# A trunk of retention, convolution and gated MLP on eight cores: q and k projected once, their halves exchanged by ScalarE, and the work around them reordered

## The diff under test

The weights of q and k are stored and projected once, 256 columns each, into two neighbouring banks. VectorE multiplies them by the cosine; then ScalarE copies them to SBUF in four copies of 32 partitions, each to the partitions of the other half of its head (`exchange`); VectorE multiplies these by the sine and adds. The exchange waits for the cosine of the same block, and the two banks are free when it ends. The second 512 tokens of k and q are projected within the first chunk of the retention. k comes first in the ring, then q and the first Conformer block. At the start GpSimd computes the first roots between its weight loads, which no longer wait for x, and the constants come after x but for the identity. The taps of the convolution (`cf_taps`, four VectorE operations) are made after chunk 2 and no longer ahead of the retention.

```diff
-    blocks = [("q", 8, 512), ("k", 8, 512), ("v", 8, 512), ("g", 8, 512)]
-    blocks += [("cf%d" % j, 8, 256) for j in range(4)]
+    blocks = [("k", 8, 256), ("q", 8, 256), ("cf0", 8, 256), ("v", 8, 512), ("g", 8, 512)]
+    blocks += [("cf%d" % j, 8, 256) for j in range(1, 4)]
...
-    T1, T2 = [place(40 + 2 * i, [512], F32) for i in range(2)], [place(44 + 2 * i, [512], F32) for i in range(2)]
+
+    T1, PQ = [place(40 + 4 * i, [2, 512], F32) for i in range(2)], [place(8 + 4 * i, [2, 512], F32) for i in range(2)]
...
-            def late_transposes(s, sub, lag):
-                for t in range(8 - lag, 8):
-                    transposes(s, sub, t)
-
-            def qk(s):
-                for pt in range(2):
-                    for which in ("q", "k"):
-                        W = ring(s, which)
-                        block_ready(s, which)
-                        ht_ready(s, "m", pt * 4 + 3)
-                        for c in range(2):
-                            for half in range(2):
-                                key = (s, which, pt, c, half)
-                                b, free = banks.take(("qk",) + key, qk_dve, key)
-                                pe.wait_ge(*free)
-                                for kc in range(8):
-                                    t = pe.e.matmul(PS[:, b, :], lhsT=W[:, kc, half * 256 + c * 128:half * 256 + (c + 1) * 128],
-                                                    rhs=HT[:, kc, pt * 512:(pt + 1) * 512], start=kc == 0, stop=kc == 7)
-                                t.then_inc(qk_mm.h, qk_mm.inc(key))
-                        if pt == 1:
-                            qk_mm.note(("block", block_no[(s, which)]))
-                    if pt == 0:
-                        late_transposes(s, "m", LAG["f"])
-
-            def ret_front(s, i):
-                l, hf = s % 2, s // 2
-                n = hf * 8 + i
+            def qk(s, which, pt):
+                W = ring(s, which)
+                block_ready(s, which)
+                ht_ready(s, "m", pt * 4 + 3)
+                key = (s, which, pt)
+                b, free = banks.take(("qk",) + key, qk_act, key, 2)
+                for f in free:
+                    pe.wait_ge(*f)
+                for c in range(2):
+                    for kc in range(8):
+                        t = pe.e.matmul(PS[:, b + c, :], lhsT=W[:, kc, c * 128:(c + 1) * 128],
+                                        rhs=HT[:, kc, pt * 512:(pt + 1) * 512], start=kc == 0, stop=kc == 7)
+                t.then_inc(qk_mm.h, qk_mm.inc(key))
+                if pt == 1:
+                    qk_mm.note(("block", block_no[(s, which)]))
+
+            def ret_vg(s, i):
...
+            def ret_scores(s, i):
+                tok = slice(i * 128, (i + 1) * 128)
+                k = (s, i)
...
-                pe.wait_ge(qk_dve, (s, "rope", "k", i // 4, 1))
+                pe.wait_ge(qk_dve, (s, "rope", "k", i // 4))
...
+                pe.wait_ge(qk_dve, (s, "rope", "q", i // 4))
...
-                    ret_front(s, i)
-                    if i < 7:
+                    ret_vg(s, i)
+                    if i == 0:
+                        cf_front(s, 0, 1)
+                        qk(s, "k", 1)
+                    ret_scores(s, i)
+                    if i == 0:
+                        qk(s, "q", 1)
+                    elif i < 7:
...
-            for t in range(8 - LAG["f"]):
+            for t in range(4):
                 transposes(0, "m", t)
             for s in range(NS):
-                qk(s)
+                qk(s, "k", 0)
+                transposes(s, "m", 6 if s > 0 else 4)
+                qk(s, "q", 0)
+                for t in range(7 if s > 0 else 5, 8):
+                    transposes(s, "m", t)
                 ret(s)
...
-                    for t in range(8 - lag, 8):
-                        evict((s, sub, t))
+                    if sub == "f":
+                        for t in range(8 - lag, 8):
+                            evict((s, sub, t))
+
+            def exchange(s, which, pt):
+
+                key = (s, which, pt)
+                w = 0 if which == "k" else 1
+                b = banks.at[("qk",) + key]
+                act.wait_ge(qk_dve, key + (0,))
+                if pt == 1:
+                    act.wait_ge(qk_dve, (s, "rope", which, 0))
+                for r in range(4):
+                    a = act.e.activation(out=PQ[w][(r ^ 1) * 32:(r ^ 1) * 32 + 32], in_=PS[r * 32:(r + 1) * 32, b:b + 2, :], func=AF.Copy)
+                a.then_inc(qk_act.h, qk_act.inc(key))
...
             for t in range(8):
                 square_x((0, "m", t))
-                if t >= 1:
+                if 1 <= t <= 4:
                     evict((0, "m", t - 1))
-            evict((0, "m", 7))
-            act.wait_ge(pv_in, "pv")
             for s in range(NS):
+                evict((s, "m", 6 if s > 0 else 4))
+                exchange(s, "k", 0)
+                for t in range(7 if s > 0 else 5, 8):
+                    evict((s, "m", t))
+                exchange(s, "q", 0)
+                if s == 0:
+                    act.wait_ge(pv_in, "pv")
                 cf_front(s, 0, 0)
                 for i in range(8):
                     ret_front(s, i)
+                    if i == 0:
+                        cf_front(s, 0, 1)
+                        exchange(s, "k", 1)
+                        exchange(s, "q", 1)
                     if i >= 1:
                         ret_norm(s, i - 1)
-                    if i < 7:
+                    if 1 <= i < 7:
                         cf_front(s, (i + 1) // 2, (i + 1) % 2)
-                    else:
+                    elif i == 7:
                         cf_conv(s, 0)
...
-            def qk(s):
-                for pt in range(2):
-                    dve.wait_ge(rope_in[pt], s)
-                    rp = ROPE[pt]
-                    for which in ("q", "k"):
-                        dst = QT if which == "q" else KT
-                        for c in range(2):
-                            key = (s, which, pt, c)
-                            dve.wait_ge(qk_mm, key + (0,))
-                            dve.e.tensor_tensor(out=T1[c], in0=bank(("qk",) + key + (0,)), in1=rp[:, 0, :], op=ALU.mult
-                                                ).then_inc(qk_dve.h, qk_dve.inc(key + (0,)))
-                            dve.wait_ge(qk_mm, key + (1,))
-                            dve.e.tensor_tensor(out=T2[c], in0=bank(("qk",) + key + (1,)), in1=rp[:, 1, :], op=ALU.mult
-                                                ).then_inc(qk_dve.h, qk_dve.inc(key + (1,)))
-                            dve.wait_ge(qk_dve, key + (1,))
-                            dve.e.tensor_tensor(out=dst[:, c, pt * 512:(pt + 1) * 512], in0=T1[c], in1=T2[c], op=ALU.add
-                                                ).then_inc(qk_dve.h, qk_dve.inc((s, "rope", which, pt, c)))
-                            if which == "q":
-                                dve.wait_ge(qk_dve, (s, "rope", which, pt, c))
-                                for r4 in range(4):
-                                    cs = slice(pt * 512 + r4 * 128, pt * 512 + (r4 + 1) * 128)
-                                    t = dve.e.tensor_tensor(out=QXT[:, c, cs], in0=QT[:, c, cs],
-                                                            in1=CST[:, C_XI + c * 128:C_XI + (c + 1) * 128], op=ALU.mult)
-                                t.then_inc(qk_dve.h, qk_dve.inc((s, "qx", pt)))
+            def cosine(s, which, pt):
+                key = (s, which, pt)
+                b = banks.at[("qk",) + key]
+                dve.wait_ge(rope_in[pt], s)
+                dve.wait_ge(qk_mm, key)
+                dve.e.tensor_tensor(out=T1[0 if which == "k" else 1], in0=PS[:, b:b + 2, :],
+                                    in1=ROPE[pt][:, 0, :].unsqueeze(1).to_broadcast([128, 2, 512]), op=ALU.mult
+                                    ).then_inc(qk_dve.h, qk_dve.inc(key + (0,)))
+
+            def sine(s, which, pt):
+                key = (s, which, pt)
+                w, dst = (0, KT) if which == "k" else (1, QT)
+                cols = slice(pt * 512, (pt + 1) * 512)
+                dve.wait_ge(qk_act, key)
+                dve.e.tensor_tensor(out=PQ[w], in0=PQ[w], in1=ROPE[pt][:, 1, :].unsqueeze(1).to_broadcast([128, 2, 512]), op=ALU.mult
+                                    ).then_inc(qk_dve.h, qk_dve.inc(key + (1,)))
+                dve.wait_ge(qk_dve, key + (1,))
+                dve.e.tensor_tensor(out=dst[:, :, cols], in0=T1[w], in1=PQ[w], op=ALU.add
+                                    ).then_inc(qk_dve.h, qk_dve.inc((s, "rope", which, pt)))
+                if which == "q":
+                    dve.wait_ge(qk_dve, (s, "rope", which, pt))
+                    xi = CST[:, C_XI:C_XI + 256].rearrange("p (c n) -> p c n", n=128)
+                    dve.e.tensor_tensor(out=QXT[:, :, cols].rearrange("p c (r n) -> p c r n", n=128),
```

(71 more changed lines are left out.)

## The computation

```python
def rotary(x, pos):
    half = x.shape[-1] // 2                 # 32 of the 64 channels of a head
    ...
    x1, x2 = x[..., :half], x[..., half:]
    return jnp.concatenate([x1 * cos - x2 * sin, x2 * cos + x1 * sin], axis=-1)

for l in range(DEPTH):                      # 2
    h = rmsnorm(x, norm_mix_pre[l])
    proj = h @ w_in[l]
    (q, k, v, g_ret, sc_b, sc_c, sc_x, cf_a, cf_b, gate_logits) = jnp.split(proj, ...)
    qh = rotary(q.reshape(B, S, 4, 64), pos)
    kh = rotary(k.reshape(B, S, 4, 64), pos) * 64 ** -0.5
    vh = v.reshape(B, S, 4, 128)
    o = head_groupnorm(retention_chunkwise(qh, kh, vh)).reshape(B, S, 512)
    y_ret = (jax.nn.silu(g_ret) * o) @ w_ret_out[l]
    ...                                     # short conv branch y_sc, Conformer branch y_cf
    merged = gates[:, :, 0] * y_ret + gates[:, :, 1] * y_sc + gates[:, :, 2] * y_cf
    x = x + rmsnorm(merged @ w_o[l], norm_mix_post[l])
    h = rmsnorm(x, norm_ffn_pre[l])
    gate, val = jnp.split(causal_dwconv(h @ w_up[l], ffn_conv_w[l]), 2, axis=-1)
    x = x + rmsnorm((silu(gate) * val) @ w_down[l], norm_ffn_post[l])
```

## Where the time went without the edit

| what | value |
|---|---|
| time, median of 3 (lowest to highest) | 2380.58 us (2380.15 to 2382.14) |
| the profiled execution: its time, its span | 2379.25 us, 2377.6 us |
| busy share of the span: PE, VectorE, ScalarE, GpSimd | 94%, 54%, 36%, 23% |
| mean granted TensorE clock of the slowest core | 0.985 of full speed |
| chain that ended last | PE 89%, VectorE 4%, DMA 2%, ScalarE 2% |
| wait of PE before its first transposes | 40.3 us |
| the chain's wait for x at the start ends | 36.1 us |
| first transposes, first matmul of q | 40.3 us, 55.1 us |
| granted clock, 1240 to 1250 us and 1250 to 1260 us | 0.72, 0.77 |
| granted clock, 624 to 660 us | 1.00 |

### Its profile

The page is one execution under the profiler, slowest core; times in us unless marked ns, Lnnn a source line. Parts: engine busy times, 40 slices in busy tenths (PEclk is TensorE's granted clock), DMA queues, the critical chain, the costliest instruction groups (busy, mean ns, idle before and its releaser), DMA issues.

```text
span 2377.6 us, 33054 instructions; the slowest of 8 cores (2363.5 to 2377.6 us)
## 1 busy us (share of the span) xinstructions
PE 2237.3 (94%) x11668; PEld 1031.9 (43%) x11668; DVE 1290.9 (54%) x1950; ACT 844.1 (36%) x1289; POOL 548.9 (23%) x649
## 2 busy tenths in 40 slices
PE   1999999998999999998989999999899999999988
PEld 1444444443444444443434444444344444444433
DVE  1654447773563545676264354667636635468742
ACT  2153225442235223543213532444322442244421
POOL 1011004442111102443111110244321111034420
PEclk9999999999999999999999999999999999999999
DMA  8335335662135343765243533276603254326511
GB/s 183 72 74 93 74 67 100 120 115 45 36 76 107 60 80 63 125 119 94 89 115 75 100 70 72 52 139 114 111 1 75 64 100 80 72 58 128 94 38 58
DMA packets 53505, 202.74 MB, mean 85 GB/s; under 512 B 8544, under 2 KB 8544, under 8 KB 46176
## 3 DMA queue, kind: packets, MB, share of 16 engines
q0 software_dynamic: 31680, 153.11, 35.6%
q1 hardware_dynamic: 21664, 47.53, 6.8%
HBM read 328.07 MB, written 8.39 MB: 142 GB/s over the span
## 4 chain that ended last, share of the span: by engine, by line
PE 89%; DVE 4%; DMA 2%; ACT 2%; issue 2%; POOL 1%; SPq 0%; DVEq 0%; ACTq 0%; POOLq 0%
PE PS L643 25%; PE PS L594 13%; PE PS L687 13%; PE PS L514 7%; PE PS L606 7%; PE PS L548 5%; PE PS L399 4%; PE PS L622 4%; PE PS L418 2%; PE PS L424 2%; PE PS L563 2%; PE PS L379 1%; DMA X<-x 1%; DMA RING<-wst 1%; PE PS L462 1%
## 5 line engine op out<-in xcount | busy, mean ns | idle before, releaser
L643 PE MATMUL PS<-HT,RING 128*128 128x512 bf16 x2816 | 620.5, 383 | 24.7 <-ACT HT L731 14.1
L643 PEld LDWEIGHTS PS<-HT,RING 128*128 128x128 bf16 x2816 | 276.7, 99 | 362.4 <-issue 40.5
L594 PE MATMUL PS<-HT,RING 128*128 128x512 bf16 x1536 | 362.8, 379 | 0.0
L687 PE MATMUL PS<-arena 128*128 128x512 bf16 x1408 | 315.9, 387 | 32.2 <-POOL arena L1263 20.8
L838 ACT ACTIVATE arena<-PS,PVt 128x1024 f32<-128x1024 f32 x176 | 195.7, 1114 | 302.0 <-PE PS L643 302.0
L1112 DVE SCALAR_TENSOR_TENSOR arena<-PS,PVt,arena 128x1023 f32<-128x1023 f32 x176 | 225.7, 1282 | 122.3 <-ACT FH L840 71.3
L1263 POOL TENSOR_TENSOR arena<-arena 128x1024 bf16<-128x1024 f32 x88 | 206.8, 2350 | 355.6 <-DVE arena L1115 175.2
L1076 DVE SCALAR_TENSOR_TENSOR arena<-arena,PS 128x512 f32<-128x512 f32 x192 | 132.0, 688 | 254.7 <-PE PS L606 236.5
L1188 POOL DMA_DIRECT2D RING<-wst x176 | 99.5, 570 | 670.4 <-PE PS L606 462.8
L828 ACT ACTIVATE arena<-PS 128x512 f32<-128x512 f32 x192 | 113.7, 596 | 357.1 <-PE PS L594 349.1
L1115 DVE SCALAR_TENSOR_TENSOR arena<-PS,PVt,arena 128x1022 f32<-128x1022 f32 x176 | 225.6, 1282 | 18.7 <-DVE arena L1112 0.5
(11 more groups left out here) (100 smaller groups left out, 2150.9 us busy)
## 6 DMA issues: line engine op xcount, KB each, us to landing
RING<-wst POOLq DMA_DIRECT2D x104, 512.0 KB, 6.6
RING<-wst POOLq DMA_DIRECT2D x32, 1152.0 KB, 9.2
RING<-wst POOLq DMA_DIRECT2D x24, 1024.0 KB, 8.7
arena<-wst POOLq DMA_DIRECT2D x44, 512.0 KB, 7.9
arena<-arena SPq DMA_DIRECT2D x256, 65.8 KB, 2.0
RING<-wst POOLq DMA_DIRECT2D x16, 768.0 KB, 14.9
X<-x SPq DMA_DIRECT2D x16, 512.0 KB, 4.4
out<-X SPq DMA_DIRECT2D x16, 512.0 KB, 2.6
```

What stands on the lines that cost most here:

```text
L594: t = pe.e.matmul(PS[:, b, :], lhsT=Wg[:, kc, br * 128:(br + 1) * 128], rhs=HT[:, kc, sl], start=kc == 0, stop=kc == 7)
L643: u = pe.e.matmul(PS[:, at[gv] + pt, :], lhsT=W[:, kc, gv * 128:(gv + 1) * 128], rhs=HT[:, kc, pt * 512:(pt + 1) * 512], start=kc == 0, st ...
L687: y = pe.e.matmul(PS[:, b + h, :], lhsT=ACTT[:, kc, t * 128:(t + 1) * 128], rhs=WD[:, kc, h * 512:(h + 1) * 512], start=kc == 0, stop=kc = ...
```

## On the chip

Slower: a run takes 1.9% more time than it did.

The changed kernel takes 2430.9 us (median), the kernel before 2381.4 us beside it: the ratio is 1.019, with a 95% interval of 1.014 to 1.025. It is slower by about 50 us, where the prediction had 2374 us, a small gain. Apart from the 2430.9 us, which is the median of all four executions (2430.7 without the one in question), comparisons and medians here leave out executions in which the cores of a die ran at a lower clock and the time was longer for it.

A forecast was written before the change was run, and what follows sets the result against it. The prediction took TensorE to bound the kernel where the change acts. Its terms by pass, 14 + 6 - 8 - 6, gave a gain of 6 us and a time of 2374 us, 8 times in 10 between 2350 and 2392.

The forecast's parts named there:

- The matmuls removed: Projection of q and k on TensorE: half of 512 matmuls go, 57.2 us or 14.3 us a pass, all on the path.
- The waits for banks: TensorE waits three times a pass: Conformer projection about 8 us, q's second half 5 us, scores of chunk 1 5 us.
- 1 to 3 us for the moved taps and a lowered clock: Pass two's retention: allowance for the convolution's moved taps and slower TensorE, 1 to 3 us, within its 8 us loss.
- The start: Pass one: Conformer projection begins some 33 us sooner; second halves (7 us) and waits (12 us) leave a gain of 14.
- Pass three: The 9.8 us wait for the first Conformer block goes, as it comes earlier in the ring: about 6 us gained net.
- Pass two: From q and k through the retention: new waits for banks outweigh the matmuls saved, a loss of about 8 us.
- pass four: From q and k through the retention: a loss like pass two's, about 6 us.
- the ring of weights: Streamed weight blocks: only the earlier Conformer block was counted; the sum had no term for delayed down projection loads.
- The strongest way to the other side: Waits of 5 to 8 us lower TensorE's clock and start loads crowd each other: 2392 us; slower had chance 0.28.
- four terms of 6 to 14 us: The four passes' net effects: gains of 14 (one) and 6 (three), losses of 8 (two) and 6 (four).

## Review

### Why the prediction was wrong

**The outcome and its main cause.** The change made the kernel slower by about 50 us (2381.4 to 2430.9 us). The main cause is the exchange of the head halves by ScalarE. It holds the two PSUM banks of each block through a cosine and four copies, 1.2 + 4 x 1.02 us, and TensorE waits 77.0 us in all for banks that the copies release, a wait that the kernel before did not have. With the exchange left out and the rest of the change in place the kernel took 2367.4 us, 63.5 us less; with the same copies made from SBUF, the banks free after the cosine, it took 2390.9 us. So, taken away in this order, 40 us come from the held banks and 23.5 us from the copies' work and the queues that they delay.

**The matmuls removed: right as a count, wrong as a gain.** The prediction took 57.2 us off the path for 256 of 512 matmuls. TensorE's busy time fell by only 21.4 us, because the matmuls that are left ran slower by 35.8 us.

**The waits for banks: right.** It named three waits a pass of about 8, 5 and 5 us, from the rotation of the banks, the place of q's second half inside chunk 0, and VectorE's state and statistics ahead of q's cosine. In pass two they are 8.2, 5.3 and 5.2 us. So the exchange's waits are the main cause of the slowdown, but they were in the sum, and they do not explain why the forecast was 57 us too low.

**The step that failed: a term mis-sized, "1 to 3 us for the moved taps and a lowered clock".** That was the size for one pass. What it stood for measured about 12 us a pass: 9 us of slower matmuls (35.8 us over the four passes) and a wait of 3.4 us for the taps. Less what was forecast, that is, as an estimate from these figures, some 40 of the 57 us; the next largest part is the MLP's 11.8 us, below. The prediction kept the clock near full speed behind waits of 5 us, having read its fall only behind a wait of 9.8 us, though in the kernel before 16 matmuls had once taken 6.4 us instead of 3.6 behind a wait of 3.2 us. The granted clock in the retention fell from 1.00 to 0.90, that is to the lower of its two levels (1.2 of 2.4 GHz) for a fifth of the time, and 16 matmuls behind a wait of 5.3 us took 6.5 us instead of 3.6. The Trainium skill ("TensorE: Matmul & The Clock Gate", "What's actually happening") says that the clock is gated to half by default and that activity releases it; the rows agree, as spare matmuls put into the waits brought the 16 matmuls behind back to 3.6 us. Yet that kernel, with three waits a pass filled, took 2429.2 us, hardly less. The low clock shows as 35.8 us of busy time, but the filling gained 3.1 us in pass two and 0.4 in pass four and lost 2 to 3 us in each of the others. In pass two the output of chunk 1 then waited 3.2 us for the norm, so the work of ScalarE and VectorE set the pace. So the 35.8 us are not shown to be a cost of their own on top of the waits; part of them stretched work that ended in the next wait anyway. The filling raised the mean clock only from 0.963 to 0.974 (0.985 before the change) and added waits itself, so what the low clock alone costs stays open.

**The taps, inside the same term.** Made in one piece of 4.6 us after chunk 2, they hold back VectorE's part of chunk 3, and TensorE waits 3.4 us for the norm. With them spread over four chunks the kernel took 2418.3 us, 12.6 us less, 3.1 us a pass; the whole term had been 1 to 3 us a pass, for taps and clock together. The kernel before made them behind q's and k's rotation, while TensorE worked.

**The start: the sooner beginning right, what it leaves wrong.** The prediction had the first Conformer projection at 55 us instead of 88.3, and 14 us of it left after the second halves and the waits. It began at 58.4 us, 30 us sooner and not 33, and 1.5 us were left at the end of the retention. The second halves took 6.9 us and the added waits 12.5 us, as forecast; what ate the rest are 9.0 us of slower matmuls, which the sum did not have (the granted clock was 0.90 from there to the layer norm, and 1.00 before the change).

**Pass three: right about the wait removed, wrong about the sum.** The wait of 9.8 us for the first Conformer block is gone. But this pass has the same kind of new waits as the others, and it lost 7.1 us where 6 were to be gained. Pass two lost 19.7 us, not 8, and pass four 15.1, not 6.

**What was put at nothing: the ring of weights.** With other block sizes and another order, a ring load of 1,024 KB came to stand directly ahead of the last load of the down projection's weights in three of the four passes, where the kernel before had that in one. TensorE waited 45.1 us in all before the down projection, against 32.3; up and down together took 11.8 us longer, in no term of the sum. With the two loads changed over these waits fell from 45.1 to 27.6 us on the same core, and cores with nearly the same granted clock were 10 to 15 us quicker. With the exchange left out, the taps spread and the loads changed over, one execution took 2335.9 us, about what the three savings add up to.

**What stays open.** The kernel without the exchange was expected at 2325 us and took 2367.4; of these 42 us about 31 are the taps and the loads, by the execution that took 2335.9 us. The rest was not tried by itself. In the rows it is the work on q's second half that VectorE does between chunk 0 and chunk 1: the output of chunk 1 waits 2.9 us for the norm there, and matmuls run slowly behind it.

**The range.** The strongest way to the other side was named, waits that lower the clock, but with a time of 2392 us. The forecast gain was the sum of four terms of 6 to 14 us with different signs, each known to some 5 us or worse; such a sum carries no sign, and the range was too narrow for it.

### What to carry to other kernels

Before work is moved from TensorE to a slower engine, ask how long that engine will hold the PSUM banks, and count the takes until the same bank comes round again: 5.3 us of holding against 3.5 us of matmuls, with only a few takes between, is a wait each time. A new wait on TensorE can have a second part, the matmuls behind it at half speed. Read it from a block of known size, and look for it behind the short waits of the trace that you have, too. Don't simply add it where another engine's queue sets the next step. After a change in the size or order of streamed blocks, look again at what stands ahead of the loads that share their queue.

### What the runs showed of the hardware

- In the changed kernel's second pass, waits of TensorE of 5.2 to 8.2 us were each followed by slow matmuls: 16 of 512 columns took 5.3 to 6.5 us instead of 3.6. After waits of 3.0 to 3.4 us it went either way: in chunk 3 of the four passes 8 of them took 2.7 to 3.6 us instead of 1.9 behind 3.4 us, but in pass three 16 took 3.6 us behind another wait of 3.4 us, as at full speed.
- A ScalarE copy of 32 partitions and 1,024 elements takes 1.015 us, and operations of the same length on all 128 partitions take 1.024 us (a square, L717) and 1.115 us (a scaled copy, L854): four copies of a quarter of the partitions cost about four times one operation on them all. The Trainium skill ("ScalarE: Activation LUTs", "Step-by-step: what each stage is for") gives one element per cycle and lane, 0.833 ns per element, whatever the function. By that rate alone, without what an operation costs beside it, an estimate for 1,024 elements is 0.85 us, and the measured 1.015 us is what counts here; that the time goes by elements per lane, not by lanes, agrees.
- From SBUF the four copies took 4.25 us, from PSUM 4.10 us: the source made no difference that mattered.
